# One list for output projection and sample merge, w_o loaded once, value and ones columns in one operand, reordered key stage

## The edit

- `_kv_plan`: the first four key steps follow the first normalised group, token chunks 4 and on are normalised later; the load of chunks 4 and on waits for the second key product, no longer for the second modulation product. Values have three f32 buffers.
- The cached context keys come in one ring unit after the key stage, with 1 KB pieces; the cached values are loaded there too.
- V_p, V_s and V_c hold, for each pair of heads, [value 0 | 64 ones | value 1]. One product of 128 columns gives the numerator and the denominator of a head. ScalarE takes two logarithms (one of each head) and an exponential, and VectorE multiplies each head by itself. The first product of a new (j, t) comes three steps after its scores, not two.
- `_late_plan`: one list for the output projection of both kinds of token, the second norm and the latent tokens' merge; w_o is loaded once (before: twice).
- The gate rows of the FFN are made in its second block (hi_ = 1), after t = 2; their weights are loaded after the output projection; up units 3 and 4 are loaded after hi_ = 2.

```diff
 def _kv_plan():
-    out += [("N", 4), ("N", 5), ("K", 0), ("N", 6), ("N", 7), ("K", 1), ("KR", 0), ("N", 8), ("K", 2), ("KR", 1), ("N", 9), ("K", 3), ("K3", 0),
...
+    out += [("K", 0), ("K", 1), ("KR", 0), ("K", 2), ("KR", 1), ("K", 3), ("KR", 2), ("V", 0), ("N", 4), ("KR", 3), ("K3", 0), ("V", 1), ("N", 5),
+            ("K3", 1), ("N", 6), ("V", 2), ("K3", 2), ("N", 7), ("V", 3), ("K3", 3)] + [("T", (1, i)) for i in range(4)]
+    out += [("K", 4), ("N", 8), ("KR", 4), ("V", 4), ("K", 5), ("N", 9), ("KR", 5), ("V", 5), ("K3", 4), ("K", 6), ("N", 10), ("KR", 6), ("V", 6),
+            ("K3", 5), ("T", (2, 0)), ("K", 7), ("N", 11), ("T", (2, 1)), ("KR", 7), ("V", 7), ("T", (2, 2)), ("K3", 6), ("T", (2, 3)), ("N", 12)]
...
 def _sample_plan(chain):
-        if i >= 2:
-            out.append(("AV", steps[i - 2]))
+        while av <= i - (2 if steps[av][2] else 3):
+            out.append(("AV", steps[av]))
+            av += 1
...
+def _late_plan():
+    S = lambda oc, names: [("S" + n, oc) for n in names]
+    out = S(0, "BD") + [("WO", 0), ("WO", 1), ("NQ", 0), ("WO", 2), ("NQ", 1), ("WO", 3), ("NQ", 2), ("WO", 4), ("NQ", 3), ("WO", 5), ("T2", (0, 0)), ("T2", (0, 1)), ("NQ", 4)]
+    out += S(0, "AC") + [("T2", (0, 2)), ("NQ", 5)] + S(1, "BD") + [("U", "g10")] + S(1, "AC") + [("T2", (0, 3))] + S(2, "BDAC") + S(3, "BD") + [("U", "g11")] + S(3, "AC")
+    out += [("U", "pn1"), ("WO", 6)] + S(4, "BD") + [("NQ", 6), ("WO", 7)] + S(4, "AC") + [("NQ", 7)] + S(5, "BD") + [("U", "up0")] + S(5, "AC") + S(6, "BDAC") + S(7, "BDAC")
+    out += [("T2", (1, i)) for i in range(4)] + [("U", "up1"), ("WO", 12), ("U", "up2"), ("WO", 8), ("NQ", 12), ("WO", 9), ("NQ", 8), ("WO", 10), ("NQ", 9), ("WO", 11), ("NQ", 10), ("NQ", 11)]
+    return out
...
-                for h in range(8):
-                    e.dma_start(out=ckb[:, h, :, :], in_=ck[h].rearrange("(p c) d -> p c d", c=4)).then_inc(*dma("ck"))
...
+        unit(("ck",), 4, [(head(h), ck[h].rearrange("(p c) d -> p (c d)", c=4)) for h in range(8)], ("ck.tr", 3))
...
+        row_unit(1, 0, 1)
+        row_unit(1, 1, 4)
...
             elif step == "AV":
-                    for den in range(2):
-                        for o in range(2):
-                            h = 2 * j + o
-                            v = ones64[:, :] if den else V_c[:, h, cc - 9, :] if ctx else V_s[:, cc, h * 64:(h + 1) * 64]
-                            i = e.matmul(ps[64 * o:64 * o + 64, bO + den, q0:q0 + n], lhsT=v, rhs=PT4[:, anum[k] % 4, o * 514 + p0:o * 514 + p0 + n],
-                                         start=s == 0, stop=s == 8, skip_group_check=True)
+                    for o in range(2):
+                        v = V_c[:, j, cc - 9] if ctx else V_s[:, cc, j]
+                        i = e.matmul(ps[:, bO + o, q0:q0 + n], lhsT=v[:, 64 * o:64 * o + 128], rhs=PT4[:, anum[k] % 4, o * 514 + p0:o * 514 + p0 + n],
+                                     start=s == 0, stop=s == 8, skip_group_check=True)
...
+                if k == (1, 2):
+                    mod_row(1, 0, "uPa")
+                    mod_row(1, 1, "uPg")
...
+            elif step == "AV" and k[2] == 8:
...
+                for o in range(2):
+                    e.activation(out=r[64 * o:64 * o + 64, :], in_=ps[64 - 64 * o:128 - 64 * o, b + o, 0:257], func=AF.Ln).then_inc(*inc("O.ln", ("s", j, t, o)))
+                e.wait_ge(*at("O.ln", ("s", j, t, 1)))
+                e.activation(out=r, in_=r, func=AF.Exp, scale=-1.0).then_inc(*inc("O.rec", ("s", j, t)))
...
-                e.reciprocal(out=r, in_=ps[:, b + 1, 0:257]).then_inc(*inc("AO.rec", (j, t)))
...
         for c in range(4):
             x_load(c)
-        e.wait_ge(*at("mod.mm", 1))
+        e.wait_ge(*at("K.mm", 1))
         for c in range(4, 12):
             x_load(c)
```

More of the change, by code:

```diff
@@ L81, in _kv_plan @@
         more = [("N", 14), ("N", 15), ("N", 16)] if g == 2 else [None] * 3
-        out += [("KS", (g, 0)), ("K3", 7) if g == 2 else None, ("KS", (g, 1)), more[0], ("R1", (g, 0)), nxt[0], ("VS", s), nxt[1], more[1],
+        out += [("KS", (g, 0)), ("N", 13) if g == 2 else None, ("KS", (g, 1)), ("K3", 7) if g == 2 else None, more[0], ("R1", (g, 0)), nxt[0], ("VS", s), nxt[1], more[1],
                 ("KS", (g, 2)), ("R1", (g, 1)), nxt[2], ("VS", s + 1), nxt[3], more[2],
@@ L158, in _sample_plan @@
             out.append(dense.pop(0))
-        if i >= 2:
-            out.append(("AV", steps[i - 2]))
-    return out + [("AV", steps[-2]), ("AV", steps[-1])] + dense
+        while av <= i - (2 if steps[av][2] else 3):
+            out.append(("AV", steps[av]))
+            av += 1
+    return out + [("AV", k) for k in steps[av:]] + dense
+def _late_plan():
[5 more added lines that the diff above has]
+    return out
 def _write_program(known):
@@ L287, in _write_program @@
     kfc = lambda c: kf[:, (c // 2) % 3, :, c % 2, :]
-    vfc = lambda c: vf[:, (c // 2) % 2, :, c % 2, :]
+    vfq = lambda q: vf2[:, :, :, :] if q % 3 == 2 else vf01[:, q % 3, :, :, :]
+    vfc = lambda c: vfq(c // 2)[:, :, c % 2, :]
+    heads = lambda V, c: V[:, c, :, :].rearrange("p j (s d) -> p j s d", s=3)[:, :, 0:3:2, :]
+    jod = lambda a: a.rearrange("p (j o) d -> p j o d", o=2)
+    th2 = lambda oc, sl: (th2a, th2b)[oc % 2][:, sl, :]
     h8 = lambda a: a.rearrange("p (h d) -> p h d", h=8)
@@ L339, in pool_engine @@
                     mod_unit(6, 3)
-                elif c == 6:
-                    for h in range(8):
-                        e.dma_start(out=ckb[:, h, :, :], in_=ck[h].rearrange("(p c) d -> p c d", c=4)).then_inc(*dma("ck"))
[L344 to L347, removed]
         e.wait_ge(*at("n.tr", (4, 3)))
         e.wait_ge(*at("K.tr", 7))
-        e.wait_ge(*at("nv0", 2))
-        e.wait_ge(*at("nv1", 3))
+        for q in range(1, 4):
+            e.wait_ge(*at("nv%d" % (q % 3), q))
         p16 = pT_p[:, :, :, :].rearrange("p g s c -> p (g s) c")
@@ L355, in pool_engine @@
         e.memset(p16[:, :, 264:272], 0.0).then_inc(*inc("P.pad"))
+        mod_unit(7, 0)
+        head = lambda h: (lambda r: r[:, h // 2, (h % 2) * 256:(h % 2 + 1) * 256])
+        unit(("ck",), 4, [(head(h), ck[h].rearrange("(p c) d -> p (c d)", c=4)) for h in range(8)], ("ck.tr", 3))
+        mod_unit(8, 3)
+        e.dma_start(out=poolw[:, :, :], in_=pool_w.rearrange("g c d -> c g d")).then_inc(*dma("tables2"))
+        e.dma_start(out=pmask[:, :], in_=pmask_d).then_inc(*dma("tables2"))
+        e.wait_ge(*at("init.ones"))
+        for h in range(8):
+            e.dma_start(out=V_c[:, h // 2, :, (h % 2) * 128:(h % 2) * 128 + 64], in_=cv[h].rearrange("(p c) d -> p c d", c=4)).then_inc(*dma("cv"))
         def eb_load(j, t):
@@ L364, in eb_load @@
             e.dma_start(out=EB[:, t, :, 0:w], in_=eb_d[j, t, :, :, 0:w]).then_inc(*dma("EB%d" % t, (j, t)))
[L366 to L368 removed]
+        mod_unit(9, 0)
         pn_unit("p", 0, 4)
[L370 removed]
+        g_unit("p", 0, 0, 3)
         g_unit("p", 0, 1, 1)
[L372 removed]
+        row_unit(0, 0, 0)
         eb_load(0, 0)
@@ L380, in pool_engine @@
         eb_load(2, 0)
-        g_unit("p", 1, 1, 0)
+        g_unit("p", 1, 1, 3)
         eb_load(2, 1)
         eb_load(3, 0)
-        o_unit("p", 0, 1)
-        o_unit("p", 1, 4)
+        o_unit(0, 1)
+        o_unit(1, 4)
         eb_load(3, 1)
-        pn_unit("s", 0, 3)
         g_unit("s", 0, 0, 2)
-        g_unit("s", 0, 1, 0)
+        pn_unit("s", 0, 0)
+        g_unit("s", 0, 1, 3)
         def xadd(key, xr, tmp):
@@ L393, in xadd @@
             e.tensor_tensor(out=xr, in0=xr, in1=tmp, op=ALU.add).then_inc(*inc("O1.x", key))
[L395 to L407, removed]
+        place = (2, 0, 3, 1, 4)
         def up_unit(i):
             unit(("up", i), place[i % 5], [(lo, wup[:, :, i * 256:(i + 1) * 256]), (hi, wup[:, :, DFF + i * 256:DFF + (i + 1) * 256])], ("up.g", (2 * i + 1, 2)))
[L412 to L424, removed]
+        n = 0
+        for step, k in late_plan:
+            if step == "U":
+                if k == "g10":
+                    g_unit("s", 1, 0, 2)
+                elif k == "g11":
+                    g_unit("s", 1, 1, 3)
+                elif k == "pn1":
+                    pn_unit("s", 1, 0)
+                else:
+                    up_unit(int(k[2]))
+            elif step == "WO":
+                e.wait_ge(*(at("xhalo") if k == 12 else at("x%d" % k, ("res", k))))
+                for j in range(2):
+                    cols = slice(j * 512, (j + 1) * 512)
+                    if k == 12:
+                        xadd((k, j), xhalo[:, cols], otmp[0:2, n % 3, :])
+                    else:
+                        xadd((k, j), xres_p[:, k, cols] if k < 8 else xres_s[:, k - 8, cols], otmp[:, n % 3, :])
+                    n += 1
+        row_unit(1, 0, 1)
+        row_unit(1, 1, 4)
         dn_units = [(j, u) for j in range(2) for u in range(3)]
@@ L441, in pool_engine @@
```

(151 more changed lines are left out.)

80 lines of the change are left out of this document (27 added, 53 removed).

## The computation

```python
def _layer(x, cond, attend, ...):
    sa, ca, ga, sf, cf, gf = _modulation(cond, w_mod, b_mod)     # silu(cond) @ w_mod + b_mod
    h = _modulated_norm(x, norm_mix_g, sa, ca)
    p, q, k, v, gp, gn = _mixer_inputs(h, w_in, q_norm_g, k_norm_g)   # h @ w_in, rms of q and k
    na = attend(q, k, v)
    pool = _pool_mixer(p, pool_w, pool_scale)
    x = x + ga * _merge(pool, na, gp, gn, w_pool_proj, w_na_proj, w_o)
    h = _modulated_norm(x, norm_ffn_g, sf, cf)
    x = x + gf * _conv_ffn(h, w_up, conv_w, conv_b, w_down)
    return x, k, v
# _merge: (sigmoid(gp) * (pool @ w_pp) + sigmoid(gn) * (na @ w_np)) @ w_o
```

## Baseline

| | us |
|---|---|
| time, median of 3 runs (lowest 906.24) | 906.56 |
| the profiled execution's own time | 904.64 |
| its span, slowest core (cores from 893.3) | 903.1 |
| TensorE busy in the span | 764.6 |
| VectorE / ScalarE / GpSimd busy | 446.3 / 367.9 / 249.0 |
| TensorE busy in 0 to 125 us | 49.7 |
| TensorE busy in 240 to 340 us, granted clock 0.83 | 79.7 |
| TensorE busy in 520 to 560 us | 29.1 |
| VectorE busy in 620 to 700 us | 68.8 |

### One profiled run, no edit

How to read it: one execution, slowest core, us unless ns; L and a number is a source line. 1 busy time by engine, 2 the same in 40 slices (tenths; PEclk the granted TensorE clock), 3 DMA queues, 4 the chain that set the end, 5 groups by cost and what they waited for, 6 DMA issues and landing times.

```text
span 903.1 us, 14582 instructions; the slowest of 8 cores (893.3 to 903.1 us)
## 1 busy us (share of the span) xinstructions
PE 764.6 (85%) x4908; PEld 405.8 (45%) x4908; DVE 446.3 (49%) x674; ACT 367.9 (41%) x642; POOL 249.0 (28%) x245
## 2 busy tenths in 40 slices
PE   0068369897778869888999977999999999999997
PEld 0034135454423323333458734655566655544443
DVE  1047235349554313223464465888888888711121
ACT  4066135587353323333263143565656565500000
POOL 2016240011100110100571280444444343422232
PEclk9999789999778889999999997999999999999999
DMA  9998980646584092811999999244333322343111
GB/s 185 205 184 152 213 138 1 94 75 85 81 152 79 6 144 36 126 30 22 289 125 153 155 122 161 26 61 58 48 48 48 48 47 36 48 94 76 53 70 70
DMA packets 91946, 86.76 MB, mean 96 GB/s; under 512 B 3298, under 2 KB 83042, under 8 KB 91876
## 3 DMA queue, kind: packets, MB, share of 16 engines
q0 software_dynamic: 75056, 57.74, 46.7%
q1 hardware_dynamic: 16820, 28.10, 10.9%
HBM read 133.09 MB, written 10.49 MB: 159 GB/s over the span
## 4 chain that ended last, share of the span: by engine, by line
PE 67%; DMA 10%; ACT 6%; issue 6%; POOL 5%; DVE 5%; ACTq 0%; POOLq 0%; DVEq 0%; SPq 0%
PE ps L774 17%; PE ps L791 12%; PE ps L778 9%; PE ps L679 5%; DMA sb_ring<-w_in 5%; PE ps L691 3%; DMA nv<-sb_vf 3%; PE ps L730 3%; DMA sb_EB<-eb 2%; PE ps L656 2%; PE ps L635 2%; PE ps L541 2%; PE ps L552 2%; PE ps L563 2%; PE ps L639 2%
## 5 line engine op out<-in xcount | busy, mean ns | idle before, releaser
L985 DVE SCALAR_TENSOR_TENSOR sb_tab<-ps,sb_cvec,sb_tab 128x510 f32<-128x510 f32 (+1 forms) x264 | 197.7, 749 | 39.1 <-ACT sb_tab L969 20.0
L774 PE MATMUL ps<-sb_hT_p,sb_ring 128*128 128x512 bf16 x704 | 156.9, 382 | 5.5 <-DVE sb_GF L977 5.5
L969 ACT ACTIVATE sb_tab<-ps,sb_cvec 128x512 f32<-128x512 f32 x132 | 102.6, 777 | 105.9 <-PE ps L774 68.6
L441 POOL TENSOR_TENSOR sb_actT<-sb_tab 128x512 bf16<-128x512 f32 x66 | 83.9, 1272 | 147.9 <-ACT sb_tab L953 147.9
L791 PE MATMUL ps<-sb_ring,sb_actT 128*128 128x512 bf16 x528 | 114.1, 379 | 0.0
L774 PEld LDWEIGHTS ps<-sb_hT_p,sb_ring 128*128 128x128 bf16 x704 | 69.1, 98 | 85.5 <-issue 7.9
L985 DVE SCALAR_TENSOR_TENSOR sb_th<-sb_th,ps 128x512 f32<-128x512 f32 (+1 forms) x48 | 33.0, 688 | 123.6 <-PE ps L691 101.1
L778 PE MATMUL ps<-sb_hT_s,sb_ring 128*128 128x258 bf16 x704 | 83.9, 279 | 1.5 <-DVE sb_hT_s L982 1.5
L791 PEld LDWEIGHTS ps<-sb_ring,sb_actT 128*128 128x128 bf16 x528 | 51.7, 98 | 62.1
L778 PEld LDWEIGHTS ps<-sb_hT_s,sb_ring 128*128 128x128 bf16 x704 | 69.8, 99 | 16.5 <-issue 1.7
L891 ACT ACTIVATE sb_PT<-ps 128x514 bf16<-128x514 f32 (+1 forms) x72 | 44.2, 614 | 71.4 <-PE ps L639 71.1
(11 more groups left out here) (167 smaller groups left out, 1079.1 us busy)
## 6 DMA issues: line engine op xcount, KB each, us to landing
sb_ring<-w_mod POOLq DMA_DIRECT2D x12, 1024.0 KB, 15.1
sb_ring<-w_up POOLq DMA_DIRECT2D x22, 512.0 KB, 8.1
sb_ring<-w_in POOLq DMA_DIRECT2D x16, 512.0 KB, 16.2
sb_xin<-xs SPq DMA_DIRECT2D x9, 512.0 KB, 7.6
sb_xin<-xp SPq DMA_DIRECT2D x8, 512.0 KB, 11.1
sb_ring<-w_in POOLq DMA_DIRECT2D x4, 1024.0 KB, 33.3
sb_ring<-w_o POOLq DMA_DIRECT2D x4, 1024.0 KB, 15.5
sb_xres_p<-xp SPq DMA_DIRECT2D x8, 512.0 KB, 8.0
```

Source lines behind the costliest of these rows:

```text
L441: e.tensor_tensor(out=dst, in0=tab[:, s, 0, :], in1=tab[:, s, 1, :], op=ALU.mult).then_inc(*inc("act.T", k))
L774: i = e.matmul(ps[:, b, :], lhsT=r[:, kc, o0:o0 + 128], rhs=hT_p[:, kc, t * 512:(t + 1) * 512], start=kc == 0, stop=kc == 7)
L969: e.activation(out=dst, in_=src, func=AF.Identity, scale=cvc[:, ch, 1:2], bias=cvc[:, ch, 3:4]).then_inc(*inc("cv.%s0" % nm, k))
L985: return e.scalar_tensor_tensor(out=out, in0=a, scalar=s, in1=b, op0=op0, op1=op1)
```

## Measured

Run time went up by 3.8%.

The change made the kernel slower: 940.75 us (median of 4 runs, 938.27 to 944.17) against 907.0 us before, a ratio of 1.0375 (1.0355 to 1.0396). The profiled execution took 938.3 us; its page is of core 3, with a span of 936.5 us. Ratios are taken from fast executions alone, so they are not exactly the quotients of the medians: in a few executions of any kernel the cores of one die run at a lower granted clock (one of the four before, at 998.3 us, was such a one).

The account below looks back on a forecast made before the run. TensorE, busy 85% of the span, was taken as the bound, so only its idle time or lesser work pays. Key stage 12, softmax-value products 8 and late stage 9 us sum to 29 us: 906.6 to 877, range 858 to 898.

Parts of the forecast that it names:

- Key stage: Key stage: third value buffer defers a store wait by two chunks, and context-key and second token loads move away; 12 us gained.
- leave this stage: Key stage: the context-key loads no longer stand there; part of the 12 us gain, with no size of its own.
- the strongest way to a slower kernel that I named: FFN: late gate weights halt TensorE, VectorE falls behind, value stores stall the key stage; 905 us, or 915; over 2% slower: 0.04.
- the value stores stalling the key stage just as long: Key stage: value stores stall it as long as before, so the 12 us is not gained; part of the 905 us case.
- moves to ScalarE: Softmax-value products: division becomes two logarithms and an exponential, mostly hidden by the later first product; 8 us counted with full-width products.
- Full-width products: Softmax-value products: two take 0.22 us, four narrow 0.34; 9 us over some 72 steps, 1 to 2 us in context attention.
- Late stage: Late stage: FFN's 5.5 us gate-row wait goes, merged list fills two 2.0 us waits; 9 us, gate rows' work only moves.

## Afterwards

### Why the prediction was wrong

I forecast 877 us, from 858 to 898, and gave slower by over 2% a chance of 0.04; it took 941 us. The main cause of the slowdown is a load at the head of GpSimd's queue that waits for a ring slot which is freed late: with only the order of three lines in that queue's list changed, so that the gate weights leave ahead of it, the kernel took 912.2 us, 33 us less by the ratios (1.0010 against 1.0375).

- **Key stage, forecast 12 us from a third value buffer, fewer loads in the stage and earlier key weights: the size was right, one of its reasons hardly.** The query stage starts 12.6 us earlier on the mean of the cores. The store of the new values is still in the chain (21.3 us from 82.3 us on, 25.6 us before), and the stop of TensorE behind it fell only from 11.7 to 9.3 us on the mean of the cores, so the third buffer won little. What is gone is a second stop, 7.1 us on the mean: before, GpSimd issued the loads of the cached keys and values for 8.4 us right behind that store, and the keys waited for it. The weights of the first keys landed at 49.4 and not 53.9 us. The parts were not tried apart. TensorE before, then after (start us, us, and in brackets how long it had stood and on whom), and the chain of waits before:

```profile
110.85 0.59 PE L532 MATMUL ps<-sb_identB,sb_kb 128*128 128x128 bf16 x4 [11.86 <-POOL sb_kb L330]
...
123.28 0.58 PE L532 MATMUL ps<-sb_identB,sb_kb 128*128 128x128 bf16 x4 [7.44 <-POOL sb_kb L330]
```

```profile
105.69 0.80 PE L511 MATMUL ps<-sb_identB,sb_xh 128*128 128x128 bf16 x6 [11.19 <-DVE sb_hT_s L994]
```

```profile
111.26 4.28 POOL sb_ckb L343 x8
115.54 2.41 POOL sb_V_c L345 x5
118.06 1.70 POOL sb_V_c L345 x3
```

- **The step that failed: the loads of the cached keys "leave this stage", taken as a gain with no price.** The keys went into a ring slot whose next load stands ahead of the gate weights in one queue. The queue stood 45.3 us on the transposes, the gate weights left at 236.5 us and not 213.8, together with the bias tables, and TensorE waited 9.6 and 17.7 us. I had read the queue's new waits only for the late stage; the strongest way to a slower kernel that I named, the FFN's gate weights landing late, did not happen: their products ran there in 3.6 us without a stop. Its other part, the value stores stalling the key stage just as long, nearly came true (VectorE stood 11.1 us on the store on the mean of the cores, 10.5 us before) and did not cost the 12 us.
- **The division "moves to ScalarE", held to be mostly hidden by a later first product: wrong.** The products no longer wait for the division (0.6 us against 7.9), but the table loads that it brings were a term put at nothing: 17 loads of 1.28 us stand between the logarithms and the tanh of the gates, where there had been one. With the logarithm replaced by a tanh, which leaves the quotients out, TensorE's waits for exponentials fell from 26.6 to 14.7 us and the kernel took 927.0 us, a ratio of 1.0179, so the loads cost 2.0%, 18 us. The Trainium skill, page "ScalarE: Activation LUTs", section "Table sets: the hidden batching unit", has exp in one set with tanh and in another with ln, and switching costs a load. The trace agrees, with its 17 loads.
- **Full-width products, forecast 9 us of product time in the latent attention and 1 to 2 us in the context attention: the work shrank as reckoned, the time did not.** After two full-width products the next row starts at 0.23 us (timeline of TensorE, kernel after, below); after the four narrow ones of the kernel before it was 0.34 us. That is 0.11 us for each of 72 steps, or 8 us. Measured was 2.8 us of the sample stage, between two kernels with the transposes of the cached keys a block earlier, one with full-width products and a tanh for the logarithm, the other with the old form. TensorE's waits for exponentials were 14.5 us with wide and 10.4 us with narrow products, so about half of the gain seems to have turned into waiting. In the context attention the new form lost 6.6 us of the 7.2 us that the stage grew: with the old form put back there alone it took 84.4 us and not 91.0. The trace offers a reason, which was not tried apart: a logarithm of 64 partitions takes 379 ns and one of 128 takes 379 to 380, so two halves cost twice, and they stand in the chain that frees the one bank of the outputs.

```profile
315.12 0.38 PE L665 MATMUL ps<-sb_PT,sb_V_c 128*128 128x257 bf16 x2
315.35 0.38 PE L646 MATMUL ps<-sb_EB,sb_identB 128*128 128x257 bf16 x2
```

- **Late stage, forecast 9 us: wrong, 0.5 us.** The late stage is 4.0 us shorter, but 3.6 us of it is the gate rows' work, which moved into the FFN, so the net is near nothing. The 5.5 us wait for the gate rows and the two of 2.0 us are gone. What came instead is seen in the trace and was not tried apart: 4.0 us for projection weights (w_np) that can only be loaded once their slot is free, 5.4 us for the second norm (line 723; 3.6 us before), and half a dozen waits of 0.4 to 1.2 us at the seams of the merged list.

In sum: -12.6 (key) + 7.2 (query) + 34.1 (sample) - 4.0 (late) + 3.5 (FFN) = 28.2 us of mean span, and 33.4 us from slowest core to slowest core (936.5 against 903.1). The changed order of loads gained 33 us by the timed runs but only 24.0 us of mean span, and 20.4 us of the slowest core's (936.5 to 916.1), between two profiled executions. Most of that gap is in the numbers: the second ran 5.6 us over its kernel's median and the first 2.5 us under its own, and the second's chip ran the kernel before in 911.1 us against 907.0. With these 20.4 becomes 32.6 us.

With the transposes of the cached keys moved a block earlier and the old form of products and division put back, the kernel took 902.6 us, 0.6% faster than before. The changed order of the loads, which cost nothing in the query stage (91.0 us with and without it), and the old form were not run together.

### What to carry to other kernels

When a load is moved into a shared ring, follow the slot's next user: in an in-order issue queue it holds every load behind it, and the held loads then leave together and slow the one that is needed first. Before a division or a norm moves to ScalarE, look which functions run around it, and count the table loads that the switches bring (17 here, 18 us). A product form that saves TensorE time pays only where TensorE is what the next step waits for.

### What the runs showed of the hardware

- Idle time cost clock as well. In the kernel after, eight products of 512 columns took 3.57 us right after the 9.6 us wait, 3.37 us after the 17.7 us wait and 1.89 us in a busy stretch; the granted clock of 245 to 300 us was 0.66, and 0.85 with the loads put in order. 3.4 to 3.6 against 1.9 us fits the lower of the two levels, 1.2 and 2.4 GHz.

```profile
254.62 3.57 PE L688 MATMUL ps<-sb_hT_p,sb_ring 128*128 128x512 bf16 x8 [9.61 <-DMA sb_ring<-w_in]
...
262.27 1.89 PE L688 MATMUL ps<-sb_hT_p,sb_ring 128*128 128x512 bf16 x8
...
282.32 0.59 PE L646 MATMUL ps<-sb_EB,sb_identB 128*128 128x257 bf16 x2 [17.72 <-DMA sb_EB<-eb]
...
283.17 3.37 PE L688 MATMUL ps<-sb_hT_p,sb_ring 128*128 128x512 bf16 x8
```

- Pairs of 64-column products in different halves of the output partitions overlap: after four of them with 257 moving columns the next row starts at 0.34 us (kernel before, 345.94 and 346.28 us), where two full-width ones need 0.23 us. The Trainium skill, page "TensorE: Matmul & The Clock Gate", section "Part 3: Packing small matmuls — row/col tiling", says that small products placed in different column groups run at the same time. The trace agrees in part: the four need 0.085 us each, less than the 0.115 us of a full-width one, but not half of it.
- A table load took 1.28 us and the next activation started within 0.02 us of its end (380.09 + 1.28, then 381.39).
